# Reordering the attention and pooling middle of a hybrid block: keys and queries first, sums on VectorE, roots on ScalarE

## The chip, the cores and the metric

The kernel runs on all 8 cores of one Trainium2 chip. Each core computes 128 of the 1024 tokens; no core talks to another, so every core reads nearly all weights from HBM (74 MB in each core). The time is the device time of the slowest core in microseconds (us), the median of several runs.

## The reference, cut to what matters

```python
h = rmsnorm(x, g_mix) * (1.0 + sc1) + sh1          # sh1, sc1, gt1, sh2, sc2, gt2 = silu(c) @ w_ada + b_ada
proj = h @ w_in                                    # 256 query, 128 key/value latent, 64 rotary, 512 pooling columns
y_mla = mla_mixer(...)                             # 4 heads; scores = q_lat . c_kv + q_rope . k_rope, chunk-causal softmax
y_pool = pool_mixer(proj[..., o3:], w_pool, pool_scale)
x = x + gt1 * (concat([y_mla, y_pool]) @ w_o)
h = rmsnorm(x, g_ffn) * (1.0 + sc2) + sh2
x = x + gt2 * ((silu(h @ w_gate) * (h @ w_up)) @ w_down)
return rmsnorm(x, g_final)

# pool_mixer: four groups of 128 channels, windows w = 2, 4, 8, 16
pooled[g] = (sum of the last w tokens of u[g]) / min(t, w) - u[g];   y[g] = pooled[g] @ w_pool[g]
```

Everything is float32. A root mean square needs `1/sqrt(mean + 1e-6)`.

## The kernel before, in words

The order of the work is written out by hand, one program for each engine, with semaphores between them. Each engine runs its program strictly in order.

**The transfers.** SyncE (SP) issues all of them on one queue. Besides a few single tiles there is a stream of 59 pieces of 1 MB (`STREAM`, L71) which goes through a ring of nine slots (`RING`). Piece *i* is issued when the reader of piece *i* - 9 has released its slot (L282). Pieces 0 to 7 hold the first scale and shift, 8 to 11 the second scale (`SC2`), 12 to 15 the first gate (`GT1_`), 16 and 17 half of `w_o`, 18 to 21 the second shift (`SH2`); then come 22 gate and up pieces, 11 down pieces and, among them, the 4 of the second gate. The last four down pieces go in quarters of 256 KB. VectorE is the reader of pieces 8 to 15: `mod_sums(n)` (L732) reads n half pieces, 16 of them before the first gate. So piece 17 waits for the second of these half pieces, 18 for the fourth, and so on up to 24 for the sixteenth. Between pieces 17 and 18 SP issues `g_final` (L320) and the other 2 MB of `w_o` (L323).

**The middle.** TensorE makes the query parts, the four groups of pooling inputs (`pool_inputs(0..3)`, L1031; 144 tokens, 16 of them from the preceding tile), transposes keys and queries (L1066 to L1079) and multiplies the queries with `w_uk` (L1083). ScalarE copies each result out of PSUM in a rounded form, VectorE takes the remainder, GpSimd copies two of them to other partitions (L373, L376). `scores(h)` (L1107) is ten matmuls for each of four heads, `row_max(h)` (VectorE, L798), the exponential (ScalarE, L490), `turn(h)` (TensorE, L1125, transposes), its copy out of PSUM half by ScalarE (L495) and half by VectorE (L811), `values(h)` (L1138), `latent_out(h)` (VectorE, L813) and `up_values(h)` (L1147). GpSimd does the whole pooling sum, one group after the other, in 30 or so small instructions (L379 to L391); `pool_mix` (L1153) is waiting for it. `mix_out(0..3)` multiplies with `w_o`; before the last of them come the two matmuls of `gate(0, hf)` (L949), which wait until all 16 half pieces are summed (`gate_acc`).

**The feed-forward part.** After the residual (L857), the squares (L548), the root (`inverse_root`, L621, on VectorE) and the transposes (L1214), all matmuls are made of three products of rounded and remainder parts: ScalarE rounds each piece (`w_hi`, L558), VectorE takes the remainder (`w_lo`, L872), TensorE multiplies (L1244, L1295).

**The end.** Gate and residual (L913, L914), squares (L605), root (L916, L917), and the product with `g_final` and the root (L413 on GpSimd, then L608 and L920), then the output.

## Time and profile before

| what | value |
|---|---|
| time, median of 3 runs | 245.03 us (244.88 to 245.54) |
| the profiled execution's own time | 246.13 us |
| its span (slowest core, core 6) | 244.3 us; the other cores 238.4 to 243.5 us |
| TensorE busy on core 6 | 224.2 us, 92% of the span |
| VectorE | 184.2 us, 75% |
| ScalarE | 120.6 us, 49% |
| GpSimd | 30.4 us, 12% |
| transfers | 74.52 MB, mean 305 GB/s, queue 1 91.4% of 16 engines |

The time of a run is some 1.8 us more than the span of its slowest core. The busy shares are of one core; TensorE's matmuls are pipelined, so its busy time overstates what it does.

### The profile page before, as it was taken

The page shows a single profiled execution, that of the slowest core. Times are in us where ns is not written, and L with a number is a line of the kernel's source. Part 1 is how long each engine was busy: PE and PEld are TensorE (multiplying, and loading weights), DVE is VectorE, ACT ScalarE, POOL GpSimd, SP SyncE. Part 2 cuts the span into 40 slices and gives each one's busy share as a digit, 9 for nine tenths or more (in the row PEclk, how much of TensorE's full clock was granted, in tenths as well). Part 3 has the DMA queues.
Part 4 walks back from the last instruction along what each step waited for, and adds up shares of the span by engine and source line. Part 5 has one row for each costly group of instructions (what it writes and reads, how often), then busy time and mean ns, then how long its engine had stood idle before and what let it go on. Part 6 is the DMA issues. An engine that isn't in the chain of part 4 may idle for free.

```text
span 244.3 us, 3087 instructions; the slowest of 8 cores (238.4 to 244.3 us)
## 1 busy us (share of the span) xinstructions
PE 224.2 (92%) x1114; PEld 176.2 (72%) x1114; DVE 184.2 (75%) x291; ACT 120.6 (49%) x203; POOL 30.4 (12%) x53
## 2 busy tenths in 40 slices
PE   7599999989978997899989999999999999999960
PEld 7368889469975986364277888888888888888640
DVE  3474576685969879842589999989988999984923
ACT  2036330134473536002389886777766665663821
POOL 4000000013028884000100000000000000000031
PEclk9999999979999999799999888888888888888885
DMA  6999999999999999999999999999999999997102
GB/s 127 296 338 342 345 334 345 347 330 348 342 338 350 343 293 331 333 355 329 341 347 338 350 317 333 350 349 339 342 327 330 357 339 353 240 320 224 53 0 86
DMA packets 12702, 74.52 MB, mean 305 GB/s; under 512 B 1415, under 2 KB 1543, under 8 KB 4494
## 3 DMA queue, kind: packets, MB, share of 16 engines
q1 hardware_dynamic: 12686, 74.31, 91.4%
q8 instruction: 9, 0.15, 0.3%
q14 instruction: 7, 0.06, 0.1%
HBM read 73.78 MB, written 0.52 MB: 304 GB/s over the span
## 4 chain that ended last, share of the span: by engine, by line
PE 78%; DVE 12%; DMA 3%; ACT 2%; issue 2%; SPq 0%; DVEq 0%; ACTq 0%
PE PS L1244 26%; PE PS L1295 14%; PE PS L983 9%; PE PS L1172 6%; PE PS L1035 3%; DMA RING<-in_stream 3%; DVE RING L747 3%; PE PS L938 3%; PE PS L1026 2%; PE PS L961 2%; PE PS L954 2%; PE PS L997 1%; DVE NEGM L801 1%; ACT PR L490 1%; PE PS L1269 1%
## 5 line engine op out<-in xcount | busy, mean ns | idle before, releaser
L872 DVE TENSOR_TENSOR RINGLO<-RING,RINGHI 128x1024 fp32r<-128x1024 f32 (+1 forms) x74 | 78.3, 1104 | 7.2 <-ACT RINGHI L558 7.2
L558 ACT ACTIVATE RINGHI<-RING 128x1024 fp32r<-128x1024 f32 (+1 forms) x74 | 66.7, 964 | 10.5 <-DMA RING<-in_stream 10.3
L1244 PE MATMUL PS<-RINGLO,H2THI 128*128 128x512 f32 x80 | 35.5, 444 | 0.0
L1244 PE MATMUL PS<-RINGHI,H2THI 128*128 128x512 f32 x80 | 34.6, 433 | 0.0
L1244 PE MATMUL PS<-RINGHI,H2TLO 128*128 128x512 f32 x80 | 34.6, 433 | 0.0
L983 PEld LDWEIGHTS PS<-WKVS,XT 128*128 128x128 f32 x128 | 21.0, 193 | 3.9 <-issue 3.9
L983 PE MATMUL PS<-WKVS,XT 128*128 128x192 f32 x128 | 23.7, 335 | 0.0
L752 DVE SCALAR_TENSOR_TENSOR SUMG<-RING,CS,SUMG 128x1024 f32<-128x1024 f32 x16 | 20.5, 1281 | 0.5
L1244 PEld LDWEIGHTS PS<-RINGHI,H2TLO 128*128 128x128 f32 x80 | 17.5, 218 | 3.6
L1244 PEld LDWEIGHTS PS<-RINGLO,H2THI 128*128 128x128 f32 x80 | 17.5, 219 | 3.1
L1244 PEld LDWEIGHTS PS<-RINGHI,H2THI 128*128 128x128 f32 x80 | 17.5, 219 | 3.1
L1295 PE MATMUL PS<-RINGLO,ATHI 128*128 128x512 f32 x44 | 19.7, 448 | 0.0
L1295 PE MATMUL PS<-RINGHI,ATLO 128*128 128x512 f32 x44 | 19.1, 433 | 0.0
L1295 PE MATMUL PS<-RINGHI,ATHI 128*128 128x512 f32 x44 | 19.0, 433 | 0.0
L413 POOL TENSOR_TENSOR XG<-XO,GFIN 128x512 f32<-128x512 f32 x2 | 2.6, 1278 | 116.8 <-DVE XO L914 116.8
L581 ACT ACTIVATE SG<-PS 128x256 f32<-128x256 f32 x11 | 4.2, 383 | 19.3 <-PE PS L1244 19.3
L747 DVE SCALAR_TENSOR_TENSOR RING<-RING,CB 128x1024 f32<-128x1024 f32 x8 | 11.3, 1432 | 0.0
L1295 PEld LDWEIGHTS PS<-RINGLO,ATHI 128*128 128x128 f32 x44 | 9.6, 219 | 2.1 <-DVE RINGLO L872 0.3
L1295 PEld LDWEIGHTS PS<-RINGHI,ATHI 128*128 128x128 f32 x44 | 9.6, 218 | 2.1 <-issue 0.3
L1295 PEld LDWEIGHTS PS<-RINGHI,ATLO 128*128 128x128 f32 x44 | 9.6, 218 | 2.0
L490 ACT ACTIVATE PR<-PS,NEGM 128x1024 f32<-128x1024 f32 x4 | 4.5, 1115 | 10.8 <-DVE NEGM L802 10.8
L432 ACT ACTIVATE XSQ<-XT 128x2048 f32<-128x2048 f32 x4 | 7.6, 1911 | 3.6 <-DMA XT<-in_x_t 3.6
(231 smaller groups left out, 354.1 us busy)
## 6 DMA issues: line engine op xcount, KB each, us to landing
RING<-in_stream SPq DMA_DIRECT2D x55, 1024.0 KB, 13.3
XT<-in_x_t SPq DMA_DIRECT2D x4, 1024.0 KB, 19.8
RING<-in_stream SPq DMA_DIRECT2D x16, 256.0 KB, 16.5
WPI<-in_w_pin SPq DMA_DIRECT2D x2, 1024.0 KB, 14.3
WO<-in_w_o SPq DMA_DIRECT2D x2, 1024.0 KB, 18.8
WQ<-in_w_q SPq DMA_DIRECT2D x1, 1024.0 KB, 34.6
WKV<-in_w_kv SPq DMA_DIRECT2D x1, 768.0 KB, 9.2
WUQ<-in_w_uq SPq DMA_DIRECT2D x1, 768.0 KB, 16.1
```

Of the source, the lines that this page charges most:

```text
L432: act.activation(XSQ[:, q % 2], XT[:, q], ACT.Square).then_inc(S["squared"], 1)
L490: act.activation(PR[:, h], PS[:, b:b + 2, :].rearrange("p a n -> p (a n)"), ACT.Exp, scale=SCALE, bias=NEGM[:, h:h + 1], accum_out=SUM[:, ...
L558: act.activation(RINGHI[:, n % HI_SLOTS, cols], RING[:, PIECE[FFN[n]] % SLOTS, cols], ACT.Copy).then_inc(S["w_hi"], 1)
L747: ins = dve.scalar_tensor_tensor(tile, tile, 1.0, CB[:], ALU.mult, ALU.mult, accum_out=CSUM[:, k:k + 1])
L752: then(dve.scalar_tensor_tensor(rows[:], tile, CS[:, k:k + 1], rows[:], ALU.mult, ALU.add))
L872: dve.tensor_tensor(RINGLO[:, slot, cols], RING[:, slot, cols], RINGHI[:, n % HI_SLOTS, cols].bitcast(F32), ALU.subtract).then_inc(S["w_lo ...
L938: ins = pe.matmul(PS[32 * g:32 * g + 32, SUM_BANK[i], :], CREP[:, 2 * q + par, :], w[:, par, half(hf)], start=(q == 0), stop=(q == 3), til ...
L983: ins = pe.matmul(PS[:, t // 2, (t % 2) * KV:(t % 2 + 1) * KV], XT[:, q, a, tok(t)], WKVS[:, 2 * q + a], start=(q == 0 and a == 0 and t % ...
L1035: ins = pe.matmul(PS[:, U_BANK[g // 2], (g % 2) * OWNW:(g % 2 + 1) * OWNW], WPI[:, g // 2, k, tok(g % 2)], HT[:, k], start=(k == 0), stop= ...
L1172: ins = pe.matmul(PS[:, hf, :], Y[:, 2 * q + a], w[:, a, half(hf)], start=(z == 0 and a == 0), stop=(z == 3 and a == 1))
L1244: ins = pe.matmul(PS[:, GU_BANK[j % 3], :], H2T[a][:, 4 * kh + k], w[b][:, k], start=(kh == 0 and k == 0 and z == 0), stop=(kh == 1 and k ...
L1295: ins = pe.matmul(PS[:, hf, :], AT[x_][:, f], w[y_][:, b % 4], start=(f == 0 and z == 0), stop=(f == FT - 1 and z == 2))
```

## The change

- TensorE: the key/value transposes and the product with `w_uk` come first, then the rotary keys and queries, and `pool_inputs(3)` last, just ahead of the scores. The rotary key transposes use PSUM banks 0 and 1 in place of 4 and 7. For head 0 the three latent products of each half come ahead of the rotary ones.
- `scores(3)` goes ahead of `up_values(0)`, `pool_mix` ahead of `up_values(1)`, `mix_out(0)` ahead of `up_values(2)`. On ScalarE `head_out(1)` goes behind the pooling outputs.
- The copy of the transposed probabilities is one instruction of 1024 columns on ScalarE; VectorE's half is gone.
- The pooling sums go from GpSimd to VectorE, for all groups at once, in three parts between the row maxima. `mod_sums` is spread anew over VectorE's program.
- Both late roots: ScalarE computes a square root with its `Sqrt` function, VectorE takes the reciprocal and makes one Newton step. A dummy `Sqrt` stands ahead of each, in a place some time before.

```diff
--- before
+++ after
@@ -246,7 +247,7 @@
     KVT_BANK = (2, 3)
-    KRT_BANK = (4, 7)
+    KRT_BANK = (0, 1)
@@ -376,21 +377,6 @@
-        pool.wait_ge(S["u_out"], 2)
-        then(pool.tensor_scalar(U[:, :, 0:HALO], U[:, :, 0:HALO], CC[:, C_FLAG:C_FLAG + 1], 0.0, ALU.mult, ALU.add))
-        for g in range(GROUPS):
-            src, dst = U[:, g], WIN[:, 0]
-            for s in range(g + 1):
-                n = 2 ** s
-                then(pool.tensor_tensor(dst[:, 2 * n - 1:], src[:, 2 * n - 1:], src[:, n - 1:OWNW - n], ALU.add))
...
-            pool.tensor_scalar(src[:, 2 * HALO:], src[:, 2 * HALO:], 1.0 / 2 ** (g + 1), 0.0, ALU.mult, ALU.add)
-            then(pool.tensor_tensor(src[:, HALO:2 * HALO], src[:, HALO:2 * HALO], inv, ALU.mult))
-            then(pool.tensor_tensor(U[:, g, HALO:], src[:, HALO:], U[:, g, HALO:], ALU.subtract))
-        pool.sem_inc(S["pooled"], 1)
@@ -470,19 +456,19 @@
         act.activation(QN[:].rearrange("p h n -> p (h n)"), PS[:, 5, :], ACT.Copy).then_inc(S["qn_ready"], 1)
-        pool_in_out(1)
...
             act.activation(CKVT[HI][:, half(i)], PS[:, KVT_BANK[i], :], ACT.Copy, scale=CC[:, C_GKV:C_GKV + 1]).then_inc(S["kvt_ready"], 1)
+        act.wait_ge(S["ql_done"], 1)
+        act.wait_ge(S["mask_ready"], 2)
+        act.activation(QL[HI][:].rearrange("p h n -> p (h n)"), PS[:, 6, :], ACT.Copy).then_inc(S["ql_ready"], 1)
         for i in range(2):
...
         act.activation(QRA[0:ROPE].rearrange("p h n -> p (h n)"), PS[0:ROPE, 5, :], ACT.Copy).then_inc(S["qrh_ready"], 1)
-        act.wait_ge(S["ql_done"], 1)
-        act.wait_ge(S["mask_ready"], 2)
-        act.activation(QL[HI][:].rearrange("p h n -> p (h n)"), PS[:, 6, :], ACT.Copy).then_inc(S["ql_ready"], 1)
+        pool_in_out(1)
         def turned(h):
-            act.wait_ge(S["p_T"], 2 * h + 1)
-            act.activation(PT[:, h, 0:4].rearrange("p t n -> p (t n)"), PS[:, 4, :], ACT.Copy).then_inc(S["pt_act"], 1)
+            act.wait_ge(S["p_T"], h + 1)
+            act.activation(PT[:, h].rearrange("p t n -> p (t n)"), PS[:, 4:6, :].rearrange("p a n -> p (a n)"), ACT.Copy).then_inc(S["pt_act"], 1)
@@ -523,11 +509,11 @@
-        head_out(1)
         act.wait_ge(S["py_done"], 1)
         ins.then_inc(S["py_ready"], 1)
+        head_out(1)
@@ -539,6 +525,13 @@
+        def deviation(i):
+            act.wait_ge(S["sse_ready"], i + 1)
+            act.wait_ge(S["ss3_done" if i else "ss2_done"], 2)
+            act.activation(STD[:, i:i + 1], SS2[:, 2 * i + 1:2 * i + 2], ACT.Sqrt, bias=SSE[:, i:i + 1]).then_inc(S["std_ready"], 1)
+        act.activation(STD[:, 0:1], ONES[:, 0:1], ACT.Sqrt)
@@ -596,6 +590,7 @@
         a_turned(NCH - 1)
+        act.activation(STD[:, 1:2], ONES[:, 0:1], ACT.Sqrt)
         for n in range(2 * NCH + 4, len(FFN)):
@@ -805,10 +801,6 @@
-        def turned(h):
-            dve.wait_ge(S["p_T"], 2 * h + 2)
-            dve.tensor_copy(PT[:, h, 4:8].rearrange("p t n -> p (t n)"), PS[:, 5, :]).then_inc(S["pt_dve"], 1)
@@ -820,30 +812,51 @@
 
-        mod_sums(2)
+        def every_other(ap, first):
+            return ap.rearrange("p (b a) n -> p a b n", a=2)[:, first]
+
+        def pool_windows(part):
+
+            sums = WIN[0], WIN[1], WIN[0], WIN[1]
+            if part == 0:
+                dve.wait_ge(S["u_out"], 2)
+                then(dve.tensor_scalar(U[:, :, 0:HALO], U[:, :, 0:HALO], CC[:, C_FLAG:C_FLAG + 1], None, ALU.mult))
+                then(dve.tensor_tensor(WIN[0][:, :, 1:], U[:, :, 1:], U[:, :, 0:OWNW - 1], ALU.add))
+            if part == 1:
+                for s in range(1, GROUPS):
+                    n, src, dst = 2 ** s, sums[s - 1], sums[s]
+                    then(dve.tensor_tensor(dst[:, s:, 2 * n - 1:], src[:, s:, 2 * n - 1:], src[:, s:, n - 1:OWNW - n], ALU.add))
+            if part == 2:
+                inv = CC[:, C_INV:C_INV + GROUPS * HALO].rearrange("p (g n) -> p g n", g=GROUPS)
+                for first in range(2):
+                    some = every_other(WIN[first][:, :, HALO:2 * HALO], first)
+                    ins = dve.tensor_tensor(some, some, every_other(inv, first), ALU.mult)
+                then(ins)
+                for g in range(GROUPS):
+                    ins = dve.scalar_tensor_tensor(U[:, g, HALO:], sums[g][:, g, HALO:], 1.0 / 2 ** (g + 1), U[:, g, HALO:], ALU.mult, ALU.subtract)
+                ins.then_inc(S["pooled"], 1)
+
+        mod_sums(1)
         row_max(0)
-        mod_sums(1)
+        pool_windows(0)
         row_max(1)
         inverse_sum(0)
-        turned(0)
-        mod_sums(1)
+        pool_windows(1)
         row_max(2)
         inverse_sum(1)
+        pool_windows(2)
+        latent_out(0)
         mod_sums(1)
-        latent_out(0)
-        turned(1)
-        mod_sums(2)
         row_max(3)
         inverse_sum(2)
+        mod_sums(1)
         latent_out(1)
-        turned(2)
         inverse_sum(3)
         mod_sums(3)
         latent_out(2)
-        turned(3)
-        mod_sums(3)
+        mod_sums(4)
         latent_out(3)
-        mod_sums(3)
@@ -856,10 +869,22 @@
+        def root_of_sums(i, root):
+            sums, done = SS2[:, 2 * i:2 * i + 2], S["ss3_done" if i else "ss2_done"]
+            dve.wait_ge(done, 1)
+            dve.tensor_scalar(SSE[:, i:i + 1], sums[:, 0:1], EPS, None, ALU.add).then_inc(S["sse_ready"], 1)
+            dve.wait_ge(S["sse_ready"], i + 1)
+            dve.wait_ge(done, 2)
+            dve.tensor_scalar(NV[:, 0, 0:1], sums[:, 1:2], SSE[:, i:i + 1], -0.5, ALU.add, ALU.mult)
+            dve.wait_ge(S["std_ready"], i + 1)
+            then(dve.reciprocal(NV[:, 1, 0:1], STD[:, i:i + 1]))
+            then(dve.tensor_scalar(root, NV[:, 1, 0:1], NV[:, 1, 0:1], NV[:, 0, 0:1], ALU.mult, ALU.mult))
+            then(dve.scalar_tensor_tensor(root, root, 1.5, NV[:, 1, 0:1], ALU.add, ALU.mult))
-        dve.wait_ge(S["ss2_done"], 2)
-        then(dve.scalar_tensor_tensor(NV[:, 0, 0:1], SS2[:, 0:1], EPS, SS2[:, 1:2], ALU.add, ALU.add))
-        inverse_root(NV[:, 2, 1:2], (NV[:, 0, 0:1], NV[:, 1, 0:1]))
+        root_of_sums(0, NV[:, 2, 1:2])
@@ -1058,7 +1081,6 @@
         ins.then_inc(S["qn_done"], 1)
-        pool_inputs(3)
@@ -1066,70 +1088,68 @@
                 ins = pe.transpose(PS[:, KVT_BANK[i], tok(t)], CKV[:, 4 * i + t], IDENT[:])
             ins.then_inc(S["kvT"], 1)
-        pe.wait_ge(S["qrn_ready"], 1)
+        pe.wait_ge(S["shift_ready"], 1)
+        pe.wait_ge(S["qn_ready"], 1)
+        for h in range(HEADS):
+            ins = pe.matmul(PS[:, 6, tok(h)], WUK[:, h], QN[:, h], start=True, stop=True)
+        ins.then_inc(S["ql_done"], 1)
         pe.wait_ge(S["krot_ready"], 1)
         for i in range(2):
-            if i:
-                pe.wait_ge(S["u_out"], 2)
+            pe.wait_ge(S["x_own"], i + 1)
             for t in range(4):
                 ins = pe.transpose(PS[0:ROPE, KRT_BANK[i], tok(t)], TMO[:, 4 * i + t, LAT:], IDENT[:])
             ins.then_inc(S["krT"], 1)
-        pe.wait_ge(S["qn_ready"], 1)
+        pe.wait_ge(S["qrn_ready"], 1)
         for h in range(HEADS):
             ins = pe.transpose(PS[0:ROPE, 5, tok(h)], QRN[:, h].rearrange("p a d -> p (a d)"), IDENT[:])
         ins.then_inc(S["qr_T"], 1)
-        pe.wait_ge(S["shift_ready"], 1)
-        for h in range(HEADS):
-            ins = pe.matmul(PS[:, 6, tok(h)], WUK[:, h], QN[:, h], start=True, stop=True)
-        ins.then_inc(S["ql_done"], 1)
-        def score_products(h, i, rotated):
+        pool_inputs(3)
+        def latent_scores(h, i, opens):
+
+            out, keys = PS[:, 2 * (h % 2) + i, :], half(i)
+            pe.matmul(out, QL[HI][:, h], CKVT[HI][:, keys], start=opens, stop=False)
+            pe.matmul(out, QL[HI][:, h], CKVT[LO][:, keys], start=False, stop=False)
+            return pe.matmul(out, QL[LO][:, h], CKVT[HI][:, keys], start=False, stop=not opens)
...
+                    pe.wait_ge(S["krh_ready"], i + 1)
+                    pe.wait_ge(S["score_lo"], 4 + i)
+                    latent_scores(h, i, True)
                 for i in range(2):
+                    ins = rotated_scores(h, i, False)
@@ -1182,18 +1201,18 @@
         values(0)
         inverse_sums(0)
         turn(1)
+        scores(3)
         up_values(0)
-        scores(3)
         values(1)
         inverse_sums(1)
         turn(2)
+        pool_mix()
         up_values(1)
-        pool_mix()
         values(2)
         inverse_sums(2)
         turn(3)
+        mix_out(0)
         up_values(2)
-        mix_out(0)
         values(3)
         inverse_sums(3)
         mix_out(1)
```

## Rows read from the trace of the kernel before

**Rows 1.** All cores: span from first to last instruction, granted TensorE clock.

```profile
core 0: 241.9 us, clock 0.973
...
core 6: 244.3 us, clock 0.894
```

**Rows 2.** Stages of core 0: start:end length, busy of each engine, clock, DMA.

```profile
132.00:165.00 33.00, 32.30 (x147) 26.36 (x146) 32.78 (x36) 27.06 (x37) 0.00 (x0) 1.00 0.99 342
```

**Rows 3.** Stages of core 6, same columns (last: DMA share, GB/s).

```profile
0.00:60.00 60.00, 54.88 (x343) 43.95 (x344) 35.13 (x73) 16.97 (x34) 6.01 (x20) 0.97 0.96 316
60.00:75.00 15.00, 13.53 (x104) 12.77 (x104) 11.99 (x34) 8.90 (x24) 3.51 (x6) 1.00 0.98 336
75.00:85.00 10.00, 8.94 (x55) 7.58 (x54) 9.42 (x18) 3.96 (x7) 9.03 (x16) 1.00 1.03 351
66.66:98.96 32.30, 26.72 (x184) 23.55 (x184) 27.33 (x49) 15.80 (x34) 20.92 (x30) 1.00 1.01 331
100.00:102.00 2.00, 2.00 (x3) 0.67 (x2) 1.82 (x3) 0.00 (x0) 0.00 (x0) 0.50 1.04 356
...
132.00:165.00 33.00, 33.00 (x132) 27.32 (x131) 31.64 (x35) 25.23 (x34) 0.00 (x0) 0.82 1.00 340
```

**Rows 4.** Chain that ended last, core 6, feed-forward part: start, length, what.

```profile
133.35 6.30 PE PS L1244 x24
...
236.08 0.70 DVE GATED L913
```

**Rows 5.** Chain that ended last, core 0, its end.

```profile
212.59 15.68 DMA RING<-in_stream
...
228.35 0.64 ACT RINGHI L558
...
229.76 3.07 PE PS L1295 x12
```

**Rows 6.** Timeline of core 6, the last root: start, length, engine, line.

```profile
237.58 1.26 POOL L413 TENSOR_TENSOR XG<-XO,GFIN 128x512 f32<-128x512 f32 x1 [4.12 <-DVE XO L914]
238.07 0.19 ACT L605 ACTIVATION_READ_ACCUMULATOR XN<-XO 128x1 f32 x1
238.29 0.57 DVE L916 SCALAR_TENSOR_TENSOR NV<-SS 128x1 f32<-128x1 f32 x1 [0.79 <-ACT XN L605]
...
239.71 0.27 DVE L631 TENSOR_SCALAR NV<-NV 128x1 f32<-128x1 f32 x1
...
240.21 0.16 DVE L642 SCALAR_TENSOR_TENSOR NV<-NV 128x1 f32<-128x1 f32 x1
```

**Rows 7.** Timeline of SP, core 6: issues of transfers, the waits inside.

```profile
58.99 18.09 SPq L284 DMA_DIRECT2D RING<-in_stream  x2
```

**Rows 8.** Timeline of TensorE, core 6: two idle times in the middle.

```profile
73.15 0.47 PE L1094 MATMUL PS<-KRB,QRB 66*128 66x512 f32 x1 [1.45 <-POOLq L362]
...
98.64 0.49 PE L1151 MATMUL PS<-OL,WUV 128*128 128x128 f32 x2 [1.92 <-DVE OL L819]
```

**Rows 9.** Timeline of VectorE, core 6.

```profile
76.64 1.22 DVE L801 TENSOR_REDUCE NEGM<-PS 128x1 f32<-128x1024 f32 x1
...
80.50 0.67 DVE L811 COPY PT<-PS 128x512 f32<-128x512 f32 x1
...
107.05 4.02 DVE L752 SCALAR_TENSOR_TENSOR SUMG<-RING,CS,SUMG 128x1024 f32<-128x1024 f32 x3
```

**Rows 10.** Timeline of ScalarE, core 6: a load of function tables.

```profile
72.65 1.28 ACT L490 ACT_TABLE_LOAD   x1
```

**Rows 11.** Chain that ended last, core 6, from `mix_out(0)` to the feed-forward part.

```profile
99.12 5.13 PE PS L1172 x8
...
113.36 1.72 PE PS L954 x4
115.07 3.43 PE PS L1172 x8
...
122.79 1.05 PE PS L946 x8
```

61 lines of the change are left out of this document (24 added, 37 removed).

## The prediction, made before the changed kernel was run

> **What bounds the kernel now.** I read the cores' spans first. They lie close together [rows 1]: core 6 ends last at 244.3 us, core 7 just before it, core 0 at 241.9. So two kinds of core have to be looked at. Next come the stages. In the feed-forward part core 6's TensorE is busy all the time, 33.00 of 33.00 us, at a granted clock of 0.82 of its upper level of 2.4 GHz [rows 3]; core 0 has 1.00 there and 32.30 of 33.00 [rows 2]. On both the transfers are busy 0.99 to 1.00 of the time, at 340 GB/s. The chain of waits says the same: on core 6 it is matmuls without a gap, 6.30 us for each pair of pieces from 133.35 to the end of the down products at 236.08 [rows 4]; on core 0 it is a transfer that is issued at 212.59 and lands at 228.3, then ScalarE, VectorE and twelve matmuls, to 232.83 [rows 5]. So core 6 ends when its feed-forward part started early enough, core 0 when the 74 MB are through. An earlier start helps core 6 alone, and only until it hangs on the last landing too; a shorter end helps both; a gap in the transfers harms both.
>
> **The end (last root).** The second sum of squares is there at 238.26, the root at 240.37 [rows 6]: one step L916 of 0.57 us and then eight small ones, the longest (L631) 0.27. The new chain is: Sqrt on ScalarE beside the step of VectorE that makes -v/2; a reciprocal, which I price as L642, 0.16; one step of two multiplications, as L631, 0.27; one as L642, 0.16; with 0.03 between them. L916 takes 0.57 because GpSimd's product L413 runs until 238.84 [rows 6]; it ends 0.02 later. If the new first step is held as long, the root is ready at 238.86 + 0.03 + 0.16 + 0.03 + 0.27 + 0.03 + 0.16 = 239.54, or 0.83 earlier. Sqrt of one column, at most as long as L916 without its hold, is ready long before. If it isn't held, the root comes 0.4 earlier still, 1.2 in all. I take 0.85, bounds 0.4 (Sqrt twice as long as I think and the two waits in series) and 1.25. The same for the first root gives nothing: TensorE gets to the transposes only at 122.79 + 1.05 = 123.84 [rows 11], when the old root's product is already there; what is late is the chain of second-shift matmuls.
> The row shows L916 ending with L413. The Trainium skill (SBUF — State Buffer, Who interferes with whom) says that a VectorE instruction with two inputs in SBUF is held by a GpSimd instruction that reads SBUF, and one with a single input outside the doubled modes is not. The new first step has one tensor input and a scalar; by that rule it isn't held, and the gain is 1.25 in place of 0.85.
>
> **The load of tables.** Two dummy Sqrt bring two more loads of 1.28 us [rows 10]. The first stands behind the last head's output, where ScalarE has nothing to do until the gate's matmuls; the second behind the last transposed activation, where it waits for down pieces. Nothing; without that cover 1.3 each, and only the second on core 0's chain.
>
> **The middle on TensorE.** From the end of the query matmuls at 66.66 to mix_out(0) at 98.96 TensorE is busy 26.72 us of 32.30 [rows 3]. Of the 5.6 idle, 1.45 is before the first scores (GpSimd's copies) and 1.92 before up_values(2), behind VectorE's sums and latent_out [rows 8]. With the rotary keys earlier and pool_inputs(3) as cover, the first goes. The row maximum of head 0 now starts at 76.64 [rows 9] behind two half pieces of sums; with one it starts as the scores end, at some 74.3, and this lead goes through the heads. I keep 0.9 of idle (the first exponential, the wide copy of head 0); up_values(2), 0.5, goes behind mix_out(0). So this starts at 66.66 + 26.7 - 0.5 + 0.9 = 93.8, 5.2 earlier. It also runs faster: after the 1.92 of idle the clock fell to 0.50, the lower level of 1.2 GHz [rows 3], and mix_out(0) took 5.13 where the later ones take 3.43 [rows 11]; without that idle time 1.7 more is won. The 1.45 did no harm to the clock. Up to the gate's matmuls this makes 6.9 earlier: 113.36 [rows 11] becomes 106.5. The wide copy costs ScalarE about 0.4 a head and frees VectorE; it is hidden beside scores(2) and (3), but for head 0.
>
> **The middle on VectorE.** Removed: four copies of 0.67 [rows 9], 2.7 us, of which 2.4 between starts. Added: the pooling sums. From 0.67 for 512 columns and 4.02 / 3 = 1.34 for 1024 I get some 0.15 + 1.1 ns a column: 572 columns 0.75, then 0.6, 0.45, 0.3, the halo 0.2, the products with the counts 0.3, four of 128 columns 1.0, 0.03 after each: 3.7 us. Net +1.2. GpSimd, which did it before, is off the path. What is late next is `gate_acc`: six half pieces stand behind latent_out(3), which needs values(3) and its inverse sums. By my order of events latent_out(3) ends at 99.0, and the sums take 6 x 1.34 = 8.05: 107.1. Bounds: 105.2 (as if VectorE never waited) and 109 (a wait as the 1.92). So TensorE, there at 106.5, waits 0.6; the gates are 6.2 earlier than now. If this idle time brings the clock down again it is 4.5; so the feed-forward part starts 4.5 to 6.9 earlier, I take 6.2.
>
> **The transfers.** SP is strictly in order. By 59 it has issued everything up to piece 16; piece 17 comes after the wait in the row that ends at 77.08 [rows 7], when two half pieces are summed. In the changed kernel the second half piece stands behind three row maxima, all the pooling and latent_out(0). By durations alone that is 72.1 + 1.3 + 3 x 1.4 + 0.3 + 3.7 + 0.35 + 1.3 = 83.2; with the waits (third scores, the inverse sums of head 0 behind the third exponential) I get 84.7. The queue until then: 17 pieces, x, and the single tiles make 27.63 MB. By the stages, 60 x 0.316 + 15 x 0.336 + 10 x 0.351 = 27.5 MB are through at 85.0 [rows 3], all at 85.4. A first byte comes perhaps 1.5 us after the issue, so the queue is empty for about 1.0 us; bounds 0 (issue at 83.2) and 3 (issue at 87). Afterwards the 3 MB of piece 17 and `w_o` cover the wait for the fourth half piece (90), and the later ones are summed faster than 1 MB in 3.1 us. So all landings behind are 1.0 later.
>
> **The sum.** Core 0: 241.9 - 0.85 + 1.0 = 242.05. Core 6: its matmuls alone would end at 236.08 - 6.2 = 229.9. But the last quarter lands at 228.3 + 1.0, and after it come core 0's 4.5 us, with the twelve matmuls at 0.82 in place of 1.00 0.65 more: 234.4. The end behind it is 244.3 - 236.08 - 0.85 = 7.4: 241.8. So the slowest core falls from 244.3 to 242.05, by 2.25: of the 6.2 won in the middle core 6 can use 1.6. The profiled execution took 246.13 for its span of 244.3; its 1.1 above the median of 245.03 I leave as an offset of the profile. 245.03 - 2.25 = 242.8.
>
> **The rivals.**
> - *The queue doesn't run dry.* Piece 17 goes out by 83.5, or the transfers have a backlog I haven't counted. For: the durations alone give 83.2. Against: the waits. Core 0 ends at 241.05, core 6 at 240.8, so 3.25 less: 241.8.
> - *Only the end counts.* The other runs may have less of core 6's low clock than the profiled one (their median is 1.1 shorter), so that they hang on the landings already. Then it is -0.85 and a gap of 0.5 to 1.0: 244.7 to 245.2, say 244.9. For: core 0 is only 2.4 below core 6. Against: both cores 6 and 7 have the low clock.
> - *Slower: the second half piece is late.* One mechanism: piece 17 waits on VectorE behind pooling sums that are slower than priced (four groups of rows in one instruction, which no row here shows), so that it goes out at 88 or later. Each us past 84 is a gap in the transfers and is never made up, as they are the bound: with a gap above 3.3 core 0 passes 244.3. With 4.5: 241.05 + 4.5 = 245.55, or 246.3 for the median. For: GpSimd needs many small steps for it. Against: a pooling price wrong by a fifth is 0.7 us, and it would have to be double.
>
> **How the numbers follow.** Forecast 0.45; no dry queue 0.22; only the end 0.13; low clock 0.10; slower 0.10. A difference below 0.3% (0.74 us) can't be told from none. Faster by more: forecast, no dry queue, low clock and a little of the end case, 0.78; within: 0.12; slower: 0.10. The forecast's own bounds are a gap of 0 to 2.5 us and a root of 0.4 to 1.25: 241.4 to 244.7. With the rivals the range is 241.0 to 245.0.
>
> **What would show it.** Last root: from second sum to root 1.3 us in place of 2.1. mix_out(0): starts near 93.8, eight matmuls in 3.4 us at clock 1.00. Gates near 107. SP: the issue of piece 17 at 84 to 86, and GB/s low in the two microseconds about 86. Feed-forward part: core 6's chain no longer matmuls alone, ScalarE waiting for transfers much before 200. Last landing on core 0 near 229. Wrong: a core that still has matmuls alone from 127 to the end; landings as early as now; or a queue empty for over 3 us.

## The result, and the profile after

The changed kernel takes 246.44 us, the median of 20 runs (244.80 to 247.88). The kernel before, run beside it, takes 245.82 us (20 runs). The ratio is 1.0066, 95% interval [1.0038, 1.0094]: slightly slower, where 242.8 us had been forecast, with a range of 241.0 to 245.0. Some executions of either kernel are several us longer, with two or more cores at a lower clock; ratios and means here leave these out.

The profiled execution of the changed kernel took 246.95 us. First the cores, as in [rows 1]:

```profile
core 0: 242.4 us, clock 0.890
...
core 2: 245.1 us, clock 0.861
...
core 6: 242.0 us, clock 0.874
```

All eight cores are at 0.86 to 0.89 over the execution; before, only cores 6 and 7 were (0.894 and 0.878). Next the stages of core 6 (columns as in [rows 3]): the heads, the time ahead of the feed-forward part, and the feed-forward part.

```profile
64.47:92.69 28.22, 26.04 (x183) 23.10 (x181) 22.81 (x50) 16.23 (x32) 7.61 (x7) 1.00 1.01 347
120.00:126.00 6.00, 6.00 (x22) 4.54 (x21) 5.50 (x10) 4.84 (x9) 0.00 (x0) 0.53 1.00 337
126.00:132.00 6.00, 6.00 (x22) 4.87 (x22) 6.00 (x6) 4.65 (x5) 0.00 (x0) 0.74 0.99 347
132.00:165.00 33.00, 33.00 (x132) 27.30 (x131) 29.36 (x33) 23.21 (x33) 0.00 (x0) 0.81 1.00 342
```

The heads are nearly as forecast: 28.22 us from the query matmuls to `mix_out(0)` in place of 32.30 (forecast 27.1), idle 2.2 in place of 5.6 (forecast 0.9). But from 120 to 126 the granted clock is 0.53, so for most of the time at its lower level of 1.2 GHz, and in the feed-forward part it is 0.81 (before: 0.82 on this core, 1.00 on core 0).

The chain that ended last, on the slowest core 2 (start, length, what), answers [rows 4]:

```profile
108.70 1.30 DVE SUMG L748
110.20 3.50 PE PS L977 x4
113.70 3.43 PE PS L1191 x8
117.13 3.72 PE PS L961 x32
...
127.57 7.42 PE PS L1279 x24
134.99 6.30 PE PS L1263 x24
...
231.38 6.32 PE PS L1314 x24
237.72 0.70 DVE GATED L938
```

The chain reaches the feed-forward part through VectorE's sums and the gates' matmuls (L977), and from 127.57 to 237.7 it is TensorE's matmuls alone, 6.30 us for each pair of pieces, as on core 6 before. The gates' four matmuls take 3.50 us here, against 1.72 in [rows 11].

Timelines of core 6 ahead of the gates, in turn TensorE, GpSimd and VectorE:

```profile
85.25 0.46 PE L1170 MATMUL PS<-OL,WUV 128*128 128x128 f32 x2 [1.76 <-DMA WPL<-in_w_pool]
108.85 1.98 PE L977 MATMUL PS<-SUMG,ONES 128*128 128x512 f32 x4 [3.24 <-DVEq L752]
...
88.77 1.82 POOL L388 TENSOR_SCALAR GAINHI<-GROW 1x1024 fp32r<-1x1024 f32 x1 [17.37 <-DMA GROW<-in_g_final]
90.67 3.20 POOL L389 TENSOR_TENSOR GAINLO<-GROW,GAINHI 1x1024 fp32r<-1x1024 f32 x1
...
88.48 1.21 DVE L743 SCALAR_TENSOR_TENSOR RING<-RING,CB 128x1024 f32<-128x1024 f32 x1
89.61 2.05 DVE L743 SCALAR_TENSOR_TENSOR RING<-RING,CB 128x1024 f32<-128x1024 f32 x1
91.59 3.37 DVE L743 SCALAR_TENSOR_TENSOR RING<-RING,CB 128x1024 f32<-128x1024 f32 x1
...
100.54 8.10 DVE L748 SCALAR_TENSOR_TENSOR SUMG<-RING,CS,SUMG 128x1024 f32<-128x1024 f32 x6
```

Three things to see. `up_values(0)` now waits 1.76 us for the transfer of `WPL`, since TensorE gets there earlier. The gates wait 3.24 us for VectorE's six last half pieces. And two half pieces L743 take 2.05 and 3.37 us in place of 1.21, while GpSimd splits the final gain (L388, L389).

Over the eight cores, before and after (means of the starts; us):

| | before | after | forecast |
|---|---|---|---|
| `mix_out(0)` | 98.5 | 92.6 | 93.8 (core 6) |
| gates | 112.3 | 108.6 | 107.1 (core 6) |
| `gate_up(1)` | 132.3 | 132.9 | 6.2 earlier |
| last landing | 228.0 | 227.9 | 1.0 later |

The lead is 5.9 us at `mix_out(0)`, 3.7 at the gates, and gone at `gate_up(1)`: between the last two the kernel before takes 19.9 to 20.5 us on each core, the changed one 23.0 to 25.0. On core 6 the matmul of `gate_up(1)` comes at 131.9 in place of 133.2, 1.3 us earlier.

### The profile page after: what moved, and what is told of

The parts are those of the page before. It is cut to its first block, busy times and chain, and to the rows that moved or that the text cites. A ratio compares the mean times of both kernels' runs of the same rounds, so it can differ in the third digit from the quotient of the medians.

```text
span 245.1 us, 3074 instructions; the slowest of 8 cores (242.0 to 245.1 us)
## 1 busy us (share of the span) xinstructions
PE 225.4 (92%) x1114; PEld 178.2 (73%) x1114; DVE 185.3 (76%) x290; ACT 126.2 (51%) x209; POOL 15.7 (6%) x30
## 4 chain that ended last, share of the span: by engine, by line
PE 56%; DMA 25%; DVE 8%; SPq 7%; issue 1%; ACT 1%; POOL 0%; DVEq 0%; ACTq 0%
PE PS L1263 26%; PE PS L1314 14%; DMA RING<-in_stream 14%; DMA WPL<-in_w_pool 12%; SPq L285 5%; DVE SUMG L748 4%; PE PS L1279 3%; DVE RING L743 3%; PE PS L977 2%; PE PS L961 2%; PE PS L1163 1%; PE PS L1191 1%; PE PS L1288 1%; SPq L296 1%; PE PS L969 1%
## 5 line engine op out<-in xcount | busy, mean ns | idle before, releaser
L748 DVE SCALAR_TENSOR_TENSOR SUMG<-RING,CS,SUMG 128x1024 f32<-128x1024 f32 x16 | 20.5, 1281 | 0.6
L575 ACT ACTIVATE SG<-PS 128x256 f32<-128x256 f32 x11 | 4.2, 384 | 21.7 <-PE PS L1263 20.2
L743 DVE SCALAR_TENSOR_TENSOR RING<-RING,CB 128x1024 f32<-128x1024 f32 x8 | 11.9, 1507 | 0.0
L1163 PE MATMUL PS<-PT,CKV 128*128 128x128 f32 x64 | 9.6, 313 | 0.0
```

The source lines that it names most:

```text
L743: ins = dve.scalar_tensor_tensor(tile, tile, 1.0, CB[:], ALU.mult, ALU.mult, accum_out=CSUM[:, k:k + 1])
L748: then(dve.scalar_tensor_tensor(rows[:], tile, CS[:, k:k + 1], rows[:], ALU.mult, ALU.add))
L1163: ins = pe.matmul(PS[:, HEAD_BANK[h % 2], 0:P], CKV[:, t], PT[:, h, t], start=(t == 0), stop=(t == NT - 1))
```

## The experiments

They ran on five chips, called A to E. On each chip the kernel before ran beside them; the changed kernel did not run on A. The kernel before and the changed one were compared on B to E:

| chip | changed / before | cores under 0.91 per execution (before, changed) |
|---|---|---|
| B | 0.998 [0.9945, 1.0016] | 0, 0 |
| C | 1.0006 [0.9974, 1.0037] | 6.5, 7.7 |
| D | 1.0032 [1.0, 1.0063] | 7.0, 8.0 |
| E | 0.9993 [0.9905, 1.0082] | 0.5, 1.6 |

Each execution lists span and mean clock of each core. Sorting the cores by that clock gives the mean span of a core of a kernel near either of two values (number of cores in brackets). If the cores are taken as independent, the standard error of such a mean is 0.1 to 0.3 us, so a difference of 0.3 is not clear of nothing. For D the runs are those of e13 to e15; in the earlier run of e12 on that chip cores of the kernel before near 0.87 had 246.46:

| kernel | near 0.96 | near 0.87 |
|---|---|---|
| before | B 240.96 (168), A 243.85 (78) | C 243.38 (98), D 243.95 (42) |
| changed | B 240.08 (80) | C 243.27 (92), D 243.74 (40) |
| changed, old roots | | C 244.63 (68) |
| before, new roots | A 242.61 (30) | |
| WUV early | B 239.91 (86) | |
| WUV early, filler | B 239.83 (74) | C 241.31 (68) |
| split late, WUV early | | D 240.81 (42) |

**e1, gates behind `mix_out(3)` and the shift sums.**

```
         mix_out(2)
-        gate(0, 0)
-        gate(0, 1)
         mix_out(3)
         for q in range(4):
             sums(1, q)
+        gate(0, 0)
+        gate(0, 1)
```

> The changed kernel, but the two gate matmuls stand behind mix_out(3) and the second shift's sums on TensorE. Theory 'stall': TensorE's 3.3 us of idle ahead of the gates is what gives the middle's gain back; with 7 us of work in front of them the idle time is gone, the feed-forward matmuls (gate_up(1)) start 2 to 3.5 us earlier than in the changed kernel, and the time falls by as much: ratio to before about 0.995. Theory 'low clock': the feed-forward part is as long as before on every core at 0.81, and with several cores at 0.81 the slowest of them sets the time; then the start of gate_up(1) moves, but so does the end, by the same amount, and clocks stay at 0.81 on most cores. Rival 'transfers': the start moves and the end doesn't, since the last landing is at 228 to 230 us in any case: ratio 1.00.

Measured on A: ratio to before 0.9982 [0.9933, 1.0031]. The gates came at 113 to 116, and `gate_up(1)` at 133.7 to 137.8, against 129.8 to 134.2 in e2 beside it: the residual and its root now hang on the gates. So the wait is covered, and the feed-forward part starts later than in e2. The expected 2 to 3.5 us earlier start can't be read without the changed kernel beside it, but nothing points to it.

**e2, sixteen matmuls of ones on ones (their result is not used) ahead of the gates**, `keep_busy(16)` behind `mix_out(2)`, in place of the pause.

> The changed kernel, with 16 matmuls of 128x128 on ones (result unused) between mix_out(2) and the gates, some 3.5 us, so that TensorE is busy while it waits for the sums, and the gates start when they do now. Theory 'the idle time lowers the clock': the granted clock stays at its upper level at the gates and in the stretch before the first feed-forward matmuls (now 0.50 for 3 to 7 us on all 8 cores), and gate_up(1) starts 1.5 to 3 us earlier than in the changed kernel. Rival: the clock of 0.50 at 120 to 130 us comes from the pause behind the second shift's sums, which is still there: no difference to the changed kernel.

Measured on A: 0.995 [0.9905, 0.9996]. `mix_out(3)` ends 5.3 us after the gates begin on all eight cores (5.4 to 8.5 in the changed kernel). From gates to `gate_up(1)` it takes 19.9 to 22.1 us.

**e3, the pooling sums back on GpSimd**, the rest as changed.

> The changed kernel with the pooling sums back on GpSimd (as before, group after group), all else as changed. VectorE has 3.7 us less ahead of the gates. Theory 'stall': the gates start some 2.5 to 3.5 us earlier than in the changed kernel, TensorE waits under 1 us there, unless pool_mix waits for GpSimd, which needs 16 us from 71 us on and is done at 87 to 88, about when pool_mix starts: up to 1 us. Ratio to before about 0.99 to 0.995. Rival: VectorE's sums are held up by GpSimd while it reads SBUF, so that the gates come as late as now: ratio 1.00 to 1.007.

Measured on A: 1.0013 [0.9963, 1.0063]; gates at 109.4 to 113.5, mean 111.05, as in e2 beside it with the pooling on VectorE (111.14). TensorE still waits for VectorE at the gates, by 2.4 to 3.6 us. So the pooling is not what makes VectorE late, and the expected 2.5 to 3.5 us are not there. The split of the gain still hits half pieces (core 6: 2.05 and 2.85 us). Of the eight pauses here, four (2.4, 2.5, 3.2 and 3.6 us) were followed by a fall of the clock and four of 3.0 us were not; from gates to `gate_up(1)` it takes 21.7 us on the mean.

**e4, the kernel before with the new roots alone.**

> The kernel before with only the two roots by ScalarE. In the traces the last root is 1.0 us shorter (second sum of squares to root). If all cores end with it, the time falls by 0.8 to 1.0 us: ratio 0.996. Rival: the table loads or the dummy Sqrt cost something in the feed-forward part: ratio 1.000 or above.

Measured on A: 0.9967 [0.9877, 1.0057], too wide to tell. Cores near 0.96 have a mean span of 242.61 against 243.85 before: 1.2 us less, as much as or more than the whole change gives on B (0.9).

**e5, the changed kernel, and e6, with WUV and WPL issued three pieces earlier:**

```
-            if STREAM[i] == ("wo", WO_ORDER[0]):
+            if STREAM[i] == ("ada", 4 * GT1_ + 1):
                 sp.wait_ge(S["shp_ready"], 1)
                 sp.wait_ge(S["k_done"], 4)
                 sp.dma_start(WUV[:], w_uv).then_inc(S["uv_pool_in"], 16)
```

> The changed kernel once more, on the chip of the next three, as their measure. Theory (the lead of the middle is given back: TensorE waits 3 us for VectorE ahead of the gates, its clock then falls to 0.50 there and before the feed-forward part): gates at 108 to 110, from gates to the first matmul of gate_up(1) 23.5 to 25 us (20.0 in the kernel before), gate_up(1) at 131.5 to 134. Time within 0.5% of the kernel before. Rival (only the granted clock of 0.82 in the feed-forward part, on all eight cores of the profiled execution, ate the gain): where the cores show 0.95 over the whole execution, the changed kernel is faster than before by 1% or more and gate_up(1) starts 4 us earlier than the 132.3 of before.

> The changed kernel with the transfers of WUV and WPL three pieces earlier in SyncE's order (ahead of piece 13 in place of 16). up_values(0) waits for them in the changed kernel (2.5 us on its slowest core). Theory: they land at 75 to 79, up_values(0) starts at 81.5 to 83 on all cores, everything up to up_values(3) is 1 to 4 us earlier on the cores that waited; but the gates wait for VectorE's last half pieces, which hang on latent_out(3), so they come 1 to 3 us earlier at best, 107 to 109 on each core, and the pause ahead of them with its low clock stays: from gates to gate_up(1) 23.5 to 25. gate_up(1) 130 to 132.5; time 0.3 to 0.8% below the changed kernel. Rival (that wait costs nothing, since VectorE's sums set the gates anyway): gates and time as in the changed kernel, within 0.3%.

Measured on B: 0.998 [0.9945, 1.0016] and 0.997 [0.9938, 1.0001]. The cores of both were near 0.96 (all 80 of e5, 86 of 88 of e6), and still the changed kernel was not 1% faster, so the low clock of the feed-forward part alone did not eat the gain. WPL lands at 75.5 to 76.5 in place of 84 to 86.6, gates come 1.0 us earlier on the mean (107.97 against 108.94). And e6 shows what the pause does. TensorE, cores 0 and 3 of the same execution:

```profile
108.41 1.98 PE L977 MATMUL PS<-SUMG,ONES 128*128 128x512 f32 x4 [3.28 <-DVEq L752]
110.23 3.60 PE L1191 MATMUL PS<-WO,Y 128*128 128x512 f32 x8
...
109.38 3.67 PE L977 MATMUL PS<-SUMG,ONES 128*128 128x512 f32 x4 [3.68 <-DVEq L752]
112.84 3.65 PE L1191 MATMUL PS<-WO,Y 128*128 128x512 f32 x8
```

And the stage of core 3 behind its pause:

```profile
110.00:112.00 2.00, 2.00 (x4) 0.68 (x3) 0.15 (x1) 0.60 (x1) 0.00 (x0) 0.50 0.94 348
```

Both paused over 3 us; core 3's clock fell to 0.50, core 0's didn't. Core 3 fell again between 122 and 130. From gates to `gate_up(1)` core 0 takes 20.0 us, core 3 23.8.

**e7, e6 with `mix_out(3)` ahead of the gates** (a diff like that of e1, the gates still ahead of the shift sums).

> As the run with WUV and WPL early, and mix_out(3) ahead of the two gate matmuls, so that TensorE does the last eight output matmuls (3.4 us) where it now waits for VectorE. Theory: no pause above 1 us ahead of the gates; gates at 108 to 110, right behind mix_out(3), which ends at 107.5 to 109 in place of 113.3 to 117; the second-shift sums start 4 us earlier; clock stays at its upper level; gate_up(1) starts at 126 to 129 and the time falls by 1 to 1.5% against the changed kernel where the cores have a low clock in the feed-forward part, by 0.5% where they have not (there the landings of 228 to 230 end it). Rival (the fall of the clock belongs to the pauses at 120 to 130, not to the one ahead of the gates): mix_out(3) ends early, but clock 0.50 before gate_up(1) remains and gate_up(1) starts at 130 or later.

Measured on B: 0.9964 [0.9934, 0.9994]. `mix_out(3)` ends at 106.5 to 109.3, gates at 106.6 to 109.2, `gate_up(1)` at 125.2 to 129.7, mean 128.1, 3.5 us ahead of e5. Its cores have 239.87 (96), against 240.08 in e5. So the expected 0.5% on such cores is not there either.

**e8, e6 with the filler of e2.**

> As the run with WUV and WPL early, and sixteen matmuls of ones on ones (128 columns each, results not used) ahead of the gates, so that TensorE doesn't pause there. Theory: gates at 107.5 to 109.5, mix_out(3) 5.3 us behind them at the upper clock (5.4 to 8.5 in the changed kernel), from gates to gate_up(1) 20 to 21.5, so gate_up(1) at 128 to 131; time 0.5 to 1% below the changed kernel. Rival (clock falls anyway at the later pauses): from gates to gate_up(1) 23 or more, time as with the transfers early alone.

Measured on B: `gate_up(1)` at 126.7 to 129.6, mean 127.75, 3.8 us earlier than in e5 beside it and 2.6 earlier than in e6, from which it differs by the filler alone. The gates come at 107.5 on the mean (e6: 108.0), and from there to `gate_up(1)` it takes 20.2 us in place of 22.3. So what the pause costs here is the clock behind it. The gates of core 0:

```profile
106.92 1.98 PE L977 MATMUL PS<-SUMG,ONES 128*128 128x512 f32 x4
```

The time: 0.9984 [0.9948, 1.002], cores at 239.83 against 240.08. So near 0.96 those 3.8 us are worth 0.25, which is not clear of nothing; of the expected 0.5 to 1% nothing is seen. The last landing, 228.4, is no earlier. The chain that ended last on core 2 goes through an earlier transfer:

```profile
186.02 21.12 DMA RING<-in_stream
...
209.59 14.78 PE PS L1315 x57
```

On the eight cores the last transfer on the chain lands at 207 to 223; behind it come ScalarE, VectorE and matmuls alone. In the changed kernel near 0.87 (first profile) the chain of seven cores waits for no transfer after 46 us. So a core near 0.96 hangs on the stream of transfers, but not on its last landing alone.

**e9, e10, e11: the changed kernel, the same with the old roots, and e8 again, on a chip whose cores are mostly near 0.87.**

> The changed kernel a third time, as the measure of the next two, with the kernel before beside it. Theory: a core's time depends on the clock it is granted in the feed-forward part. A core near 0.96 over the whole execution hangs on its last landing and gains about 1 us (the root) against such a core of the kernel before; a core near 0.87 hangs on its matmuls, 102.9 us from the first matmul of gate_up(1), and gains less than 1 us, since that matmul starts no earlier. The slowest core's time then follows how many cores have the low clock: with none the ratio to before is 0.995 to 0.998, with most of them 1.00 to 1.01. Rival: the change makes each single core slower at either clock.

> The changed kernel with both roots as in the kernel before (nine small steps on VectorE, no Sqrt, no dummy table loads), all else unchanged. Theory (the new root is what the change gives, and it gives it at the end of every core): from the second sum of squares to the root 2.1 us in place of 1.1, spans of cores at like clock 0.8 to 1.2 us longer than the changed kernel's; 0.3 to 0.5% slower. The first root still gives nothing. Rival (the root's microsecond is covered by GpSimd's product or the last output): spans as the changed kernel's within 0.3 us.

> The kernel with WUV and WPL early and sixteen matmuls ahead of the gates again, beside the changed kernel. It starts gate_up(1) at 126.7 to 129.6, some 4 us ahead of the changed kernel. Theory: on cores near clock 0.96 that is worth 0 to 0.3 us, as the last landing at 227 to 230 ends them; on cores near 0.87 it is worth 2 to 4 us, as these hang on their matmuls. So where most cores have the low clock this kernel is 1 to 1.5% faster than the changed one, elsewhere it is level. Rival: an earlier start brings more cores the low clock or lowers it further, and nothing is gained there either.

Measured on C: 1.0006 [0.9974, 1.0037], 1.0058 [1.0014, 1.0103] and 0.9911 [0.9879, 0.9944]. The old roots cost 1.36 us a core near 0.87 (244.63 against 243.27), the filler with early WUV (two edits) gives 1.96 (241.31), for a `gate_up(1)` at 128.6 in place of 133.6 (132.5 without two cores of e9 that were late from the heads on). The chains of all eight cores of e11 go through a transfer that lands at 206 to 224, so a core near 0.87 too can't use the whole of such a lead.

The changed kernel without its roots is slower than before by 1.25 (244.63 against 243.38): the reordered middle has a cost of its own there, and the root's gain pays for it. On cores near 0.87 the theory held (0.1 us of gain); that a core near 0.96 gains 1 us rests on B (0.9) and E (1.0), since C has four such cores of the changed kernel. That each core is slower did not come true.

The last root, core 2 of e10:

```profile
239.69 0.19 ACT L597 ACTIVATION_READ_ACCUMULATOR XN<-XO 128x1 f32 x1
...
239.91 0.57 DVE L939 SCALAR_TENSOR_TENSOR NV<-SS 128x1 f32<-128x1 f32 x1 [0.79 <-ACT XN L597]
...
242.08 0.72 ACT L600 ACTIVATE XO<-XG,NV 128x512 f32<-128x512 f32 x1 [2.21 <-DVEq L941]
```

and of the changed kernel, same core, answering [rows 6]:

```profile
239.22 1.26 POOL L399 TENSOR_TENSOR XG<-XO,GFIN 128x512 f32<-128x512 f32 x1 [5.30 <-DVE XO L939]
239.71 0.19 ACT L600 ACTIVATION_READ_ACCUMULATOR XN<-XO 128x1 f32 x1
239.99 0.29 ACT L532 ACTIVATE NV<-SS,NV 128x1 f32<-128x1 f32 x1
240.00 0.21 DVE L880 TENSOR_SCALAR NV<-SS,NV 128x1 f32<-128x1 f32 x1 [0.80 <-ACT XN L600]
240.31 0.17 DVE L882 RECIPROCAL NV<-NV 128x1 f32<-128x1 f32 x1
...
241.08 0.72 ACT L604 ACTIVATE XO<-XG,NV 128x512 f32<-128x512 f32 x1 [0.79 <-DVEq L941]
```

From the second sum of squares to the last product it takes 2.20 us with the old root, 1.18 with the new one. That is 1.0 us; the 1.36 between the spans lies within twice its standard error (0.2) of it.

**e12, e11 and four more matmuls of ones ahead of the shift columns**, where TensorE waits 0.7 us for ScalarE.

> The kernel with WUV and WPL early and sixteen matmuls ahead of the gates, with four more such matmuls ahead of the shift columns, where TensorE waits 0.7 us for ScalarE's EV; in two runs of that kernel one and five of eight cores still went to clock 0.50 between 119 and 130. Theory (any short pause of TensorE in the middle can bring that fall, and the filler keeps it away): from gates to gate_up(1) 19.9 to 20.3 us on all eight cores, gate_up(1) at 126.5 to 129. Time: 0.8 to 1.3% below the kernel before where most cores are near 0.87, 0.3 to 0.6% below it where they are near 0.96. Rival (the fall at 119 to 130 has nothing to do with that pause, but with what all cores draw together): one or more cores still take over 21.5 us from gates to gate_up(1).

Measured on D: 0.9896 [0.9816, 0.9975]; from gates to `gate_up(1)` 20.0 to 20.9 us on all eight cores, where 19.9 to 20.3 had been expected. In e8 one core and in e11 four took over 20.5, up to 23.0. All twenty-four cores of this run, e16 and e17, which share the second filler, stay at 20.9 or less.

**e13 to e16: what makes VectorE late.** e14 changes one line of the changed kernel, on GpSimd:

```
         pool.wait_ge(S["s_done"], HEADS)
+        pool.wait_ge(S["gate_acc"], 1)
         then(pool.tensor_scalar(GAIN[HI][0:1], GROW[0:1], 1.0, 0.0, ALU.mult, ALU.add))
```

e13 is the changed kernel beside it, e15 is e14 with WUV and WPL early, e16 adds six matmuls of ones ahead of the gates and four ahead of the shift columns.

> The changed kernel as the measure of the next three. Two of VectorE's half pieces L743 take 2.0 and 3.1 to 3.4 us while GpSimd splits the final gain, TensorE waits 2.6 to 3.7 us at the gates, and from gates to gate_up(1) it takes 21 to 25 us.

> The changed kernel with GpSimd's split of the final gain waiting for the sums of the first gate, and nothing else changed. Theory (that split, on one partition, holds VectorE's half pieces and so the gates): all eight L743 take 1.2 us, the gates come 2 to 3 us earlier, at 105 to 107.5, TensorE waits 0.3 to 1.3 us for them, and on at least six of eight cores mix_out(3) ends 5.3 to 5.4 us behind the gates' start; gate_up(1) 3 to 6 us earlier than in the changed kernel. Time: about 0.8% below the changed kernel where most cores are near 0.87, 0.1% where they are near 0.96. Rival (VectorE is late through its order of work: six half pieces stand behind latent_out(3)): L743 is shorter but VectorE then waits for TensorE and ScalarE instead, the gates come less than 1 us earlier and the wait of about 3 us stays.

> As the last one, and WUV and WPL three pieces earlier. Theory: up_values(0) no longer waits, the last head's values come 1 to 2 us earlier on the cores that waited, gates at 104.5 to 106; TensorE's wait there 1 us or less; gate_up(1) at 125 to 127 on most cores, 5 us ahead of the changed kernel. Rival as before: gates at 107 or later.

> As the last one, with six matmuls of ones ahead of the gates and four ahead of the shift columns, as cover for what is left of the two pauses. Theory: gates at 105 to 106.5, from there to gate_up(1) 19.9 to 20.5 on all eight cores, gate_up(1) at 125 to 127; the fastest of all kernels tried where the cores are near 0.87 (1.2% or more below the kernel before), and 0.3 to 0.6% below it where they are near 0.96, since landings end it there. Rival: with the wait so short the filler only delays, and this kernel is level with the one without it.

Measured on D: 1.0032 [1.0, 1.0063], 0.9885 [0.9835, 0.9935], 0.9914 [0.9861, 0.9967]; for e16 a single execution that can be compared, 241.83 us. Core 6 of e14, GpSimd, VectorE and TensorE:

```profile
107.89 1.03 POOL L389 TENSOR_SCALAR GAINHI<-GROW 1x1024 fp32r<-1x1024 f32 x1 [36.77 <-DVEq L753]
109.01 2.34 POOL L390 TENSOR_TENSOR GAINLO<-GROW,GAINHI 1x1024 fp32r<-1x1024 f32 x1
...
89.88 1.22 DVE L744 SCALAR_TENSOR_TENSOR RING<-RING,CB 128x1024 f32<-128x1024 f32 x1
91.03 1.22 DVE L744 SCALAR_TENSOR_TENSOR RING<-RING,CB 128x1024 f32<-128x1024 f32 x1
...
107.77 1.98 PE L978 MATMUL PS<-SUMG,ONES 128*128 128x512 f32 x4 [1.89 <-DVEq L753]
```

With the split out of the way each half piece takes 1.22 us, and GpSimd's own two steps take 1.03 and 2.34 in place of 1.82 and 3.20. The gates come 2.3 us earlier (107.47 against 109.74, means of cores 2 to 7; in the profiled execution of e14 cores 0 and 1 were late by 8 us from the query matmuls on).

But half of this was there before the split could matter: `mix_out(0)`, which waits for none of the half pieces that the split holds, starts at 92.66 against 93.92. From `mix_out(0)` to the gates it takes 14.8 us on each of these six cores and on all eight of e15, against 15.5 to 16.6 on the five of e13 where the split hits half pieces, 16.0 on the mean (on core 4 of e13 it hits none, and there it takes 14.8 too). So the split is worth 1.2 us at the gates of a core that it hits. From gates to `gate_up(1)` another 3.1 are won (21.6 against 24.7), as fewer clocks fall. The wait is 1.9 us, not under 1: what remains is the order, six half pieces behind `latent_out(3)`, so theory and rival each had a part. But a pause of 1.9 us brought the clock down on two of these six cores, and e13's pauses, 2.6 to 3.7 us but for one, did on all eight. In e15 the gates come at 104.5 to 107.9, `gate_up(1)` at 127.7 on the mean, 6.8 us ahead of e13, and a core near 0.87 ends at 240.81 against 243.74 (e14, 16 cores of four executions: 241.08).

**e17 and e18: e16 and the changed kernel again.**

> The kernel with the split of the final gain behind the gates' sums, WUV and WPL early, and ten matmuls of ones at the two pauses, once more. Theory: gates at 105 to 108, from there to gate_up(1) 20.1 to 20.7 us on all cores, gate_up(1) at 125 to 128.5, the time 1.0 to 1.5% below the kernel before where most cores are near 0.87, and 0.3 to 0.8% below where they are near 0.96. Rival (the lead is lost again behind gate_up(1), to landings, at either clock): 0.5% or less below the kernel before at either.

> The changed kernel as the measure of the last one. From gates to gate_up(1) 21 to 25 us, gate_up(1) at 131.5 to 134.5; level with the kernel before within 0.4% where most cores are near 0.87, 0.2 to 0.4% below it where they are near 0.96.

Measured on E: 0.9907 [0.9794, 1.0019] and 0.9993 [0.9905, 1.0082], both intervals wide. e17's `gate_up(1)` starts at 125.0 to 127.7, its cores near 0.96 end at 239.62 (24), those of the changed kernel at 240.06 (58), of before at 241.02 (30). The end of its core 2, as [rows 5]:

```profile
206.85 18.33 DMA RING<-in_stream
225.21 0.64 ACT RINGHI L553
...
229.30 5.49 PE PS L1317 x24
```

Here a core with the lead kept does hang on a landing near the end, as forecast for core 6. And in e18 both kinds of core stand in one execution:

```profile
core 1: 238.8 us, clock 0.964
core 4: 244.6 us, clock 0.876
```

## Why the prediction was wrong

**The end (last root): gain within its bounds.** Forecast 0.85, bounds 0.4 to 1.25; in the trace 1.0. The new first step L880 takes 0.21 us though GpSimd's product runs until 240.48, while the old step, with two inputs, ends with that product. With this the Trainium skill's rule (SBUF — State Buffer, Who interferes with whom) agrees. The 1.25 that I had for a step that isn't held did not come, as Sqrt is not "ready long before": it ends at 240.28, behind L880 (240.21), and the reciprocal starts at 240.31.

**Tables: right.** Both loads of 1.28 us lie where nothing waits (core 6: 102.5 and 202.3).

**The middle on TensorE: near, and in part by luck.** `mix_out(0)` comes at 92.7 on core 6 (forecast 93.8), its eight matmuls take 3.60 us in place of 5.13. But the query matmuls ended at 64.47 in this execution, 2.2 us earlier than in the one before, which nothing in the change explains; from there it took 28.2 us, where I had 27.1. One wait was not foreseen: with TensorE earlier, `up_values(0)` waits for WPL, whose landing before (84.7) came in time. TensorE stands ready for the gates at 108.85 - 3.24 = 105.6; I had 106.5, again with 2.2 us of it from the start.

**The middle on VectorE: the pooling right, the gates not.** The pooling takes 3.6 us (forecast 3.7). The gates were to come at 107.1; on core 6 they come at 108.85, within the bounds (up to 109). From `mix_out(0)` to the gates it takes 16.2 us, where I had 13.3. I had taken the durations of the half pieces as if they stood alone. I wrote that GpSimd, relieved of the pooling, is off the path. Its split of the final gain is on it: it now runs when VectorE does two half pieces back to back, and each of these ends some 1.1 us after GpSimd's step: 89.61 + 2.05 = 91.66 against 88.77 + 1.82 = 90.59, and 91.59 + 3.37 = 94.96 against 93.87. So each waits for the whole step. That is 3.0 us on VectorE, part of which it would have waited anyway; at the gates it is worth 1.2 in e13, and 1.4 on core 6 here (16.2 against the 14.8 of e14 and e15). The other 1.5 is the order of the work: the six last half pieces stand behind `latent_out(3)`, and TensorE still waits 1.9 us in e14, where I had 0.6. The hold is the one that I had seen on the root, and had not asked of anything else.

**The step that failed: what a pause at the gates costs.** I took a wait of 0.6 us and wrote that the feed-forward part starts 6.2 earlier, 4.5 if the clock comes down. The wait is 3.2 on core 6, and the stretch behind it 23.1 us there and 24.4 on the mean, in place of 20.0; so the feed-forward part starts 1.3 us earlier on core 6, and 0.6 later on the mean. The fall comes twice: in the gates and `mix_out(3)` (5.4 to 8.5 us in place of 5.3), and from about 120 to 128 in the first matmuls of the feed-forward part. The 1.7 us that I had read from [rows 11] is the price of one fall; here it is 4.4 for both on the mean. That price isn't the same everywhere: 2.6 in e5 on B, 1.7 in e3 on A, where the clocks of the feed-forward part are higher. In the profiles of the changed kernel and of e5, e6, e9, e10, e13 and e18, 51 cores pause there by 2.6 to 3.7 us, and on 42 of them the clock falls in the gates or `mix_out(3)` (6.8 us or more from the gates' start). In e3, on A, it falls on 2 of 6 cores with such a pause. With filler in all or most of the pause (e2, e8, e11, e12, e16, e17) it falls on none of 48 (5.3 to 5.4 us). That it is the pause that brings the fall is shown by e6 and e8, which differ by the filler alone (20.2 us in place of 22.3 behind the gates); why some cores were spared is not known.

**The transfers: wrong, in the other direction.** I had piece 17 issued at 84.7 and a gap of 1.0 us. It goes out at 82.1 to 83.6 on seven cores (the sum by durations alone gave 83.2), and nothing is lost. On core 7 it goes out at 85.5, the gap is there, and its last landing, 229.8, is 1.8 later than before:

```profile
84.00:86.00 2.00, 2.00 (x11) 1.60 (x10) 1.49 (x3) 1.31 (x2) 0.00 (x0) 1.00 0.49 188
86.00:88.00 2.00, 2.00 (x19) 1.96 (x18) 1.56 (x4) 0.43 (x2) 0.00 (x0) 1.00 0.48 70
```

The rival that the queue doesn't run dry was right in its mechanism. And the landing at 228.3, which I took for the last quarter's, is that of the fourth last on core 0; its last lands at 230.2, and core 6's at 229.3.

**The sum, and the rivals.** Core 6 was to hang on its last landing. It doesn't: 131.9 and 102.9 us of matmuls at 0.81 make 234.8. The rival of more cores at the low clock came true with all eight, and its price, 243.5, was wrong through its clause "even then matmuls end before the landings, 229.9", which took the 6.2 for granted. With `gate_up(1)` at 134.8 on core 2 the matmuls end at 237.7. The rival that only the end counts is what happens where cores are near 0.96: -0.9 us on B (e5), and 3.8 us of lead there are worth 0.25 (e8). Where the pauses are filled (e11 on C), or the split is moved (e14 on D), the ratio is 0.991 and 0.989, about the 0.9% that I had forecast: with the pause covered or shortened much of the lead is kept, and on such cores it counts. (In e11 the earlier WUV has a share.) The forecast range ended at 245.0; the slower side was given to a late second half piece, which is not what happened.

**What stays open.** On C and D, with nearly all cores near 0.87 in both kernels, the ratio is 1.0006 and 1.0032, in the first comparison 1.0066; the intervals of the last two overlap. Part of the difference may be that the kernel before had fewer such cores there (two in its profiled execution, against 6.4 of 8 on the mean of the changed one's); its other executions have no clocks to show it, so this is argued, not shown. Why a core gets 0.81 or 1.00 in the feed-forward part isn't settled either; it differs by chip more than by kernel.

## What to carry to other kernels

When work leaves a helper engine, look at what moves up behind it, and with whom it then shares memory: one wait, which keeps a two-step split on one partition off VectorE's sums, turned the changed kernel from level with the one before into 1.1% faster than it (e13, e14; four executions of e14). A lead has to be followed to the end with its pauses: each wait of TensorE that the lead opens can cost more in clock than in time. Matmuls whose result isn't used kept the clock up there and did not delay the gates (e6, e8). And price a gain for each kind of core: some 4 us of earlier start were worth 0.25 us on cores near 0.96, whose chains already went through transfers after 200 us (e5, e8), and 2 us on those near 0.87, which had ended on matmuls alone from 46 us or earlier (e9, e11).
